# Expert loop of a mixture-of-experts layer: the selector's turns moved into another row of turns and into another PSUM bank

### What does this kernel compute?

```python
def moe(h, w_router, b_router, w_gate, w_up, w_down, ws_gate, ws_up, ws_down):
    x = h.reshape(-1, D)                      # 264 x 1024
    scores = jax.nn.sigmoid(x @ w_router)     # 64 experts
    ...                                       # group-limited top 8 of 64
    combine = jnp.zeros((T, N_EXPERTS)).at[jnp.arange(T)[:, None], eidx].set(wts)
    for gi in range(N_GROUPS):
        sl = slice(gi * EXPERTS_PER_GROUP, (gi + 1) * EXPERTS_PER_GROUP)
        hg = jnp.einsum('td,edf->tef', x, w_gate[sl])     # 1024 -> 256
        hu = jnp.einsum('td,edf->tef', x, w_up[sl])       # 1024 -> 256
        hw = jax.nn.silu(hg) * hu * combine[:, sl, None]
        routed = routed + jnp.einsum('tef,efd->td', hw, w_down[sl])   # 256 -> 1024
    shared = (jax.nn.silu(x @ ws_gate) * (x @ ws_up)) @ ws_down
    return routed + shared
```

### Which lines change?

The three selector turns leave their place between gate's and up's products and go between the turns of the hidden and of the next pair's rows; they write bank 1 (up's) instead of bank 4. ScalarE copies `selT` behind the copy of the turned hidden instead of ahead of it. VectorE forms the index behind the additions of the product put back instead of ahead of the gating. The up product now waits until the `selT` copy of the pair before has read bank 1; the rows' turns no longer wait for a `selT` copy.

```diff
--- before.py
+++ after.py
@@ -1083,7 +1083,7 @@
                 def slots():
 
                     for t in range(3):
-                        last = tr(psum[:, 4, t * TR:(t + 1) * TR], slotsel[0:TR, t].rearrange("p a s -> p (a s)"))
+                        last = tr(psum[:, 1, t * TR:(t + 1) * TR], slotsel[0:TR, t].rearrange("p a s -> p (a s)"))
                     last.then_inc(S["slot_tr"], 1)
 
                 def first_slots(r, j):
@@ -1143,10 +1143,8 @@
                             pe.wait_ge(S["gsil"], done1 - 1 + ONE)
                             product(0)
 
-                            pe.wait_ge(S["sel"], r * SEL_R + i * EBODY + (b + 3))
-                            slots()
-
                             pe.wait_ge(S["ghid"], done1 - 1 + ONE)
+                            pe.wait_ge(S["selT_sb"], r * SEL_R + i * EBODY + (b + 2))
                             product(1)
 
                             pe.wait_ge(S["os_a"], done1 - 1 + ONE)
@@ -1160,8 +1158,10 @@
                                 last = tr(psum[:, 0, (2 + j) * P:(3 + j) * P], ghid[:, j])
                             last.then_inc(S["ht_mm"], 1)
 
+                            pe.wait_ge(S["sel"], r * SEL_R + i * EBODY + (b + 3))
+                            slots()
+
                             pe.wait_ge(S["gat_" + "ab"[nb]], r * GAT_R + i * 32 + 16 * ((b + 1) // 2 + 1))
-                            pe.wait_ge(S["selT_sb"], r * SEL_R + i * EBODY + (b + 3))
                             rows_in(xg[nb], r * CB_R + i * 32 + (8 * b + 6) + BACK0)
 
                             pe.wait_ge(S["ht_sb"], done1 + ONE)
@@ -1414,7 +1414,7 @@
                 end = act.value_load(nrounds[0:1, l:l + 1], min_val=1, max_val=(l + 1) * MAXR)
 
                 def slot_tokens(jj):
-                    f(selT[jj], psum[:, 4, 0:T], ACT.Copy).then_inc(S["selT_sb"], 1)
+                    f(selT[jj], psum[:, 1, 0:T], ACT.Copy).then_inc(S["selT_sb"], 1)
 
                 act.wait_ge(S["slot_tr"], first * SEL_R + 1)
                 slot_tokens(0)
@@ -1440,11 +1440,11 @@
                             act.wait_ge(S["unit_used"], used0 + 2 + USED0)
                             act.wait_ge(S["ghid"], done1 - 1 + ONE)
                             f(gsil, psum[:, 0, 0:DE], ACT.Silu).then_inc(S["gsil"], 1)
-                            act.wait_ge(S["slot_tr"], r * SEL_R + i * EBODY + (b + 3))
-                            slot_tokens((b + 2) % 4)
                             act.wait_ge(S["ht_mm"], done1)
                             act.wait_ge(S["unit_used"], used0 + 4 + USED0)
                             f(ghT, psum[:, 0, 2 * P:4 * P].rearrange("p (j s) -> p j s", j=2), ACT.Copy).then_inc(S["ht_sb"], 1)
+                            act.wait_ge(S["slot_tr"], r * SEL_R + i * EBODY + (b + 3))
+                            slot_tokens((b + 2) % 4)
                             rows_in(r * XT_R + i * 8 + (2 * b + 2))
                             act.wait_ge(S["unit_used"], used0 + 6 + USED0)
                             f(gout_tiles[:, :, 0:64], psum[:, 2, :].rearrange("p (d c) -> p c d", c=DT), ACT.Copy).then_inc(S["os_a"], 1)
@@ -1920,14 +1920,13 @@
                             used0 = r * RU + i * (EBODY * PU) + b * PU
                             choose(i * 8 + (2 * b + 4))
                             take_weights(b, i * 8 + 2 * b, r * XT_R + i * 8 + (2 * b + 2))
-                            take_slots((b + 2) % 4, r * SEL_R + i * EBODY + (b + 3))
-
                             dve.wait_ge(S["gsil"], done1 + ONE)
                             dve.wait_ge(S["wt_set"], done1 + ONE)
                             dve.wait_ge(S["unit_used"], used0 + 4 + USED0)
                             V.scalar_tensor_tensor(ghid.rearrange("p j f -> p f j"), gsil.rearrange("p (f j) -> p f j", j=2), wt[:, b:b + 1], psum[:, 1, 0:DE].rearrange("p (f j) -> p f j", j=2), ALU.mult, ALU.mult).then_inc(S["ghid"], 1)
                             dve.wait_ge(S["cb_add"], r * CB_R + i * 32 + 8 * b + BACK0)
                             add_back(r * CB_R + i * 32 + 8 * b)
+                            take_slots((b + 2) % 4, r * SEL_R + i * EBODY + (b + 3))
                             dve.wait_ge(S["unit_used"], used0 + 6 + USED0)
                             V.tensor_copy(gout_tiles[:, :, 64:128], psum[:, 3, :].rearrange("p (d c) -> p c d", c=DT)).then_inc(S["os_b"], 1)
                     dve.wait_ge(S["cb_add"], r * CB_R + DT * NPAIR + BACK0)
```

### Where does the old version spend its time?

How to read it: one execution, slowest core, us unless ns; L and a number is a source line. 1 busy time by engine, 2 the same in 40 slices (tenths; PEclk the granted TensorE clock), 3 DMA queues, 4 the chain that set the end, 5 groups by cost and what they waited for, 6 DMA issues and landing times. The chain is left out here.

```text
span 1521.7 us, 29209 instructions
## 1 busy us (share of the span) xinstructions
PE 1461.2 (96%) x11007; PEld 974.7 (64%) x11007; DVE 620.7 (41%) x1627; ACT 300.3 (20%) x624; POOL 115.0 (8%) x120
## 2 busy tenths in 40 slices
PE   5999899999999999999998998899999999999997
PEld 2667786656666666666664787666666666666665
DVE  2038664633433334333345143633434334343344
ACT  0023112311111111111113222321111111111113
POOL 0000350100000000000000000100000000000000
PEclk9999899999999999999999999899999999999999
DMA  9996525989999999999985952389999999999980
GB/s 391 379 373 273 183 49 239 372 333 395 419 420 420 418 402 417 418 405 417 411 359 209 366 201 84 140 324 408 410 420 420 418 415 412 414 415 418 414 347 29
DMA packets 81355, 523.22 MB, mean 344 GB/s; under 512 B 14208, under 2 KB 14336, under 8 KB 21014
## 3 DMA queue, kind: packets, MB, share of 16 engines
q1 hardware_dynamic: 68710, 496.20, 80.2%
q0 software_dynamic: 12592, 26.26, 5.1%
HBM read 537.18 MB, written 4.74 MB: 356 GB/s over the span
## 5 line engine op out<-in xcount | busy, mean ns | idle before, releaser
L713 PE MATMUL psum<-ring,arena 128*64 128x256 f32 (+2 forms) x5424 | 700.4, 413 | 2.4 <-ACT arena L1284 2.3
L713 PEld LDWEIGHTS psum<-ring,arena 128*64 128x64 f32 (+1 forms) x5424 | 365.3, 137 | 294.3 <-issue 158.8
L1284 ACT ACTIVATE arena<-psum 128x512 f32<-128x512 f32 (+3 forms) x465 | 210.8, 488 | 1013.1 <-PE psum L713 526.4
L713 PE MATMUL psum<-arena 128*128 128x264 f32 (+2 forms) x2032 | 288.5, 314 | 8.8 <-issue 5.4
L713 PEld LDWEIGHTS psum<-arena 128*128 128x128 f32 (+1 forms) x2032 | 227.5, 167 | 68.5 <-issue 35.1
L1905 DVE TENSOR_TENSOR arena<-arena,psum 128x264 f32<-128x264 f32 x528 | 226.5, 429 | 9.3 <-PE psum L713 2.0
L713 PE MATMUL psum<-hT,ring 128*128 128x264 f32 x928 | 214.0, 388 | 5.2 <-DVE hT L1611 2.7
L713 PEld LDWEIGHTS psum<-hT,ring 128*128 128x128 f32 x928 | 174.9, 191 | 46.6 <-issue 18.9
L1932 DVE COPY arena<-psum 128x512 f32<-128x512 f32 x64 | 44.2, 691 | 274.1 <-PE psum L713 274.1
L678 POOL DMA_INDIRECT arena<-h_rows,slot_idx x68 | 67.5, 993 | 967.2 <-DVE slot_idx L1894 911.8
L716 PEld LDWEIGHTS psum<-K,arena 128*128 128x128 f32 (+5 forms) x969 | 107.0, 140 | 37.5 <-issue 28.1
(11 more groups left out here) (209 smaller groups left out, 476.0 us busy)
## 6 DMA issues: line engine op xcount, KB each, us to landing
ring<-in_moe_w_gate SPq DMA_DIRECT2D x128, 1024.0 KB, 10.8
ring<-in_moe_w_up SPq DMA_DIRECT2D x128, 1024.0 KB, 12.0
ring<-in_moe_w_down SPq DMA_DIRECT2D x128, 1024.0 KB, 9.1
ring<-in_w_mod SPq DMA_DIRECT2D x48, 1024.0 KB, 9.0
ring<-in_ab_w_in SPq DMA_DIRECT2D x13, 1024.0 KB, 8.4
ring<-in_gm_w_in SPq DMA_DIRECT2D x8, 1024.0 KB, 8.1
ring<-in_ab_w_out SPq DMA_DIRECT2D x4, 1024.0 KB, 7.2
ring<-in_gm_w_out SPq DMA_DIRECT2D x4, 1024.0 KB, 6.1
```

The costliest lines, as they stand in the source:

```text
L713: return nc.tensor.matmul(out, lhsT, rhs, start=start, stop=stop)
L1284: return nc.scalar.activation(out, in_, func, **kw)
```

### How long did it take before?

| what | value |
|---|---|
| time, median of 3 | 1525.66 us (1521.96 to 1526.45) |
| the profiled execution: its own time, its span | 1523.53 us, 1521.7 us |
| PE busy | 1461.2 us (96%) |
| PE weight loads busy | 974.7 us (64%) |
| DVE busy | 620.7 us (41%) |
| ACT busy | 300.3 us (20%) |
| POOL busy | 115.0 us (8%) |
| DMA | 523.22 MB, mean 344 GB/s |
| stretch 400 to 790 us, inside the first layer's expert loop | PE busy throughout, granted clock 1.00, DMA mean 414 GB/s |

### What happened to the run time?

The edit saved 1.1% of the run time.

The changed kernel takes 1508.42 us, the median of 6 runs (1502.66 to 1510.9), beside 1524.34 us of the kernel before, also 6 runs: a ratio of 0.9885 with a 95% interval of 0.9869 to 0.9902, or 15 to 20 us less. The profiled executions have spans of 1500.9 and 1521.7 us.

The account below looks back on a forecast made before the run. TensorE was taken to bound the expert loop. Per pair, 0.37 us of seam less 0.25 for the turns leaves 0.12, plus 0.08 makes 0.2; 64 pairs take about 13 us off 1525.7: 1513 us, between 1504 and 1525.

Parts of the forecast that it names:

- TensorE sets the pace: Expert loop: TensorE's stretches follow each other without waiting for data, 15.87 us a pair, about 1016 us for 64 pairs.
- What the turns cost in their new place: Row of turns: three selector turns of 88 columns add about 0.25 us a pair, from 0.12 us per 128-column turn.
- What leaving the seam saves: Between gate's and up's products: taking the turns out saves 0.37 us a pair, plus an estimated 0.08 us.
- smoother products: Gate and up following each other as down and gate do: estimated to save another 0.08 us a pair.
- The later gather: Gather goes out near 514.8 instead of 506.37 us, lands at 523.1, needed at 527.4: 4.3 us of slack.
- The fear that it would land over 4.3 us slower: Later gather beside the weights' loads: each pair waits, 0.5 us a pair giving 1545 us; slower by over 0.3%: chance 0.11.
- Some 3% of DMA speed left: DMA engines: 430 GB/s in one 2 us window against 414 needed on average, some 3% left before they take over.

### Why was the prediction right, and where its reasons were off?

**The main cause.** The kernel became 1.15% faster (ratio 0.9885, 0.9869 to 0.9902) because TensorE's three selector turns, which use all 128 columns of its array, no longer stand between gate's and up's products, which use it as two 64-column halves. Each pair of experts loses two changes of the array's division, 0.30 us in all; 64 pairs make 19.2 us of the 20.8 us by which the profiled span fell. The medians differ by 15.9 us; the profiled execution of the changed kernel is the fastest of its six. Three runs pin it down:

- with the turns moved to between up's product and the full-width product put back, and VectorE forming the index later, but bank and ScalarE's order as before, the kernel took 1504.07 us beside 1526.44 us, and the pair 15.56 us, as in the changed kernel (15.57 us; 15.87 before), though turns still stood between two products there;
- with the turns left in place but made as products on 64-column halves, which take twice the time (0.46 us against 0.23), the kernel was still faster than before, 1522.95 us beside 1526.44 us;
- with the turns made twice in place the kernel took 1541.38 us (one run) beside 1526.44 us, 0.23 us more a pair: three turns have the same price there as elsewhere, and the 0.30 us is a fixed cost of going there and back.

The traces show where the cost arises: where the division changes, the weight load starts together with its product, and within one division ahead of it. In the kernel before, the load ahead of the selector turns started at 503.89 us and they at 503.90 us, after 0.39 us in which the loads stood idle; the one ahead of the product put back likewise (507.88 us both, 0.39 us idle), though products stand on both sides of that change; on the way back to halves, ahead of down, both started at 512.73 us, after 0.17 us. From the product put back to the turns, both at full width, the load started 0.22 us early (511.32 and 511.54 us). The Trainium skill's page TensorEngine Tiling (Array Packing), section Key Properties, says that a change of tiling mode, not merely of tile, drains TensorE; these traces agree. The Trainium skill's page TensorE: Matmul & The Clock Gate, section Step-by-step: what each phase is for, says that TensorE can pull weight loads ahead of products in flight; these rows show that lead being lost where the division changes.

**TensorE sets the pace: right.** The prediction took the pair's 15.87 us as TensorE's own. What left or entered TensorE's stretches changed the pair's length one for one, in the change and in all three runs above, and no load ended a wait of TensorE between 330 and 770 us.

**What the turns cost in their new place: right.** About 0.25 us was forecast, from 0.12 us for each 128-column turn; 0.23 us was measured.

**What leaving the seam saves: right in kind, somewhat small.** The prediction counted 0.37 us from the seam's start to up's start, and another 0.08 us for smoother products, 0.45 us in all. It was 0.53 us. The rows of the seam, the place between gate's and up's products, hold only part of the cost: down, gate and up take 10.49 us when nothing cuts into them, 3.50 each, while before the change up alone took 3.60 us and down with gate 7.04 us. The term mis-sized is those 0.08 us, which measured 7.04 + 3.60 - 10.49 = 0.15 us: it counted only what up's product lost, and measured that against down and gate, which the seam lengthened too. So the sum was 0.2 us a pair and 13 us, against 0.30 us a pair and 19.2 us; that the median fell by only 15.9 us brought the forecast nearer to it than its sum was. The time forecast, 1513 us, is 4.6 us above the measured 1508.42 us, within the range of 1504 to 1525 us. The prediction also did not name the mechanism; it took the saving from how down and gate follow each other, and did not say why turns in the seam should cost more than in the row.

**The later gather: right.** It was forecast to go out 3.3 us after the row of turns begins and to have 4.3 us to spare. It goes out 509.18 - 506.50 = 2.7 us after, lands in 8.2 us (median), and its rows are turned at 506.50 + 15.57 = 522.07 us: 4.7 us to spare. The fear that it would land over 4.3 us slower did not come true; the longest landing is 9.9 us.

**Some 3% of DMA speed left: not borne out, and the limit not found.** The prediction read it from one 2 us window of 430 GB/s. The changed loop moves 419 to 421 GB/s over each 100 us from 400 to 700 us (411 to 420 GB/s before), and its loads land later and later as a layer goes on. Up's loads in the changed kernel, issued between 330 and 430 us, and between 630 and 730 us (the last number is the median time to landing):

```profile
ring<-in_moe_w_up SPq DMA_DIRECT2D x14, 1024.0 KB, 13.5
...
ring<-in_moe_w_up SPq DMA_DIRECT2D x12, 1024.0 KB, 18.5
```

In the kernel before, in the same two stretches:

```profile
ring<-in_moe_w_up SPq DMA_DIRECT2D x14, 1024.0 KB, 11.4
...
ring<-in_moe_w_up SPq DMA_DIRECT2D x12, 1024.0 KB, 12.1
```

Before, the landing time stayed nearly level; now it grows by 5 us in 300 us, 19 pairs. A weight tile's place in the ring is needed again two pairs after its release less its product's own time, about 2 * 15.57 - 3.5 = 27.6 us, so that no pair has had to wait: the layer's 32 pairs end first. The growth suggests, but does not show, that the ring's stock is being eaten up and that the loads are at or just under the pace of the products. The run that should have shown the limit, with the product put back cut to 8 columns, did not: the pairs averaged 15.5 us, but with TensorE's granted clock down at 0.93 to 0.94 and no wait for a load. How much faster this loop could get before the loads stop it stays open.

### What carries over to other kernels?

Read the tile shapes in TensorE's rows as well as the times: where `128*64` stands beside `128*128`, the change costs, here 0.30 us for there and back. Put small full-width work (turns, products with the identity) where the division changes anyhow, or make it in the neighbours' division, even if it then takes longer itself. To find what a cut costs, compare the whole uncut row with the cut one, for about half of the cost here (0.15 of 0.30 us) lay outside the small group's own time; and take a rate of transfer from stretches of many bodies, not from a short window.

### What did the runs show of the hardware that was not expected?

- The DMA engines of the one core at work held 419 to 421 GB/s over each 100 us from 400 to 700 us, nearly all of it read from HBM. The Trainium skill's page DMA: Bandwidth & Descriptors, section Specifications, states about 358 GB/s of HBM per core, half of what two cores share, and a fabric ceiling of 435 GB/s. One core alone got more than that share here; the ceiling was not reached.
- Less work for TensorE need not be less time. With the product put back cut from 264 to 8 columns the granted clock was 0.77 on average between 618.50 and 624.00 us, the stretch behind those products and their waits, a mean of its levels of 2.4 and 1.2 GHz, and of two pairs in a row one was 1.6 us longer than the other (16.29 and 14.66 us). The whole kernel gained nothing (1509.05 us, one run, beside 1508.42 us).
